# A two-layer hybrid decoder step: where the streamed weight chunks are dealt among the side tasks

## The edit

The order of the chunks and all arithmetic stay. In the second sample attention (n = 1) TensorE gets k-steps after each sample's product in place of whole chunks after some, and the other engines' splits are placed to suit. In the three convolutions ahead of the norms, the chunk that VectorE placed after each convolution now comes before its fourth tap, and ScalarE's chunk after each activation comes before it. The chunk behind the retention's inner scores becomes eight k-steps, and a chunk is placed after the second head of the delta rule's samples. One of the four chunks ahead of the RG-LRU's output is placed ahead of the third norm.

```diff
--- before.py
+++ after.py
@@ -859,14 +859,16 @@
 
                         pe.wait_ge(sem.qr_ok, base.qr_ok + 2 * n + 1)
                         to_rows(qhl, 0, (0, 2 * NB)).then_inc(sem.qr_mm, 1)
-                        deal(n, 10, 1)
+                        fill(10)
                         pe.wait_ge(sem.qr_ok, base.qr_ok + 2 * n + 2)
                         for b in range(NB):
                             if b >= 2:
                                 pe.wait_ge(sem.kv_used, base.kv_used + NB * n + b - 1)
                             pe.matmul(bb[:, b % 2, :], hi(pick)[:, b:b + 1].to_broadcast([2 * NB, P]), hi(qrow), start=True, stop=True)\
                                 .then_inc(sem.qb_mm, 1)
-                            deal(n, (0, 8, 8, 8, 8, 8, 8, 12)[b], int(b in (3, 5, 7)))
+                            fill(((0, 8, 8, 8, 8, 8, 8, 12), (0, 8, 8, 8, 8, 9, 8, 9))[n][b])
+                        if n:
+                            stream(4)
                         pe.wait_ge(sem.lx_ok, base.lx_ok + n + 1)
                         if n:
                             pe.matmul(bb[0:32, 2, 0:KS + 1], tb("rep_heads")[0:NB, :], maskrow, start=True, stop=True,
@@ -1036,7 +1038,10 @@
                                       start=True, stop=True)
                             mm = pe.matmul(bb[:, 2, h * P:(h + 1) * P], kk[:, h, P:NP], qq[:, h, P:NP], start=True, stop=True)
                         mm.then_inc(sem.pt_mm, 1)
-                        stream(1)
+                        if n:
+                            fill(8)
+                        else:
+                            stream(1)
 
                     def out_and_state(n, pt0, pt1, v0, v1, kz):
 
@@ -1146,7 +1151,7 @@
                                 mm = pe.matmul(bb[:, 2 + j, :], hi(ktok(n))[32 * j:32 * j + 24, h * P:(h + 1) * P], hi(vmask(n))[32 * j:32 * j + 24, :],
                                                start=True, stop=True)
                             mm.then_inc(sem.op_mm, 1)
-                            if h % 2 == 0:
+                            if h % 2 == 0 or m == 1:
                                 stream(1)
                             if m < 7:
                                 count()
@@ -1195,7 +1201,7 @@
                         mm.then_inc(sem.lru_mm, 1)
                         stream(1)
                     pe.wait_ge(sem.lru_act, base.lru_act + 2)
-                    stream(4)
+                    stream(3)
 
                     pe.wait_ge(sem.lru_o, base.lru_o + 1)
                     for h in range(NH):
@@ -1480,10 +1486,9 @@
                     stream(1)
                     eps = tb("eps")
                     for i, s in enumerate((GQ, GK, GV)):
-                        stream(1)
+                        stream(2)
                         ahead()
                         conv_out(i, s)
-                        stream(1)
                     stream(1)
                     act.wait_ge(sem.conv_act, base.conv_act + 3)
                     squares(1, H(GQ))
@@ -1506,13 +1511,14 @@
                         stream(1)
                     stream(1)
                     stream(1)
-                    stream(1 + NH + NH // 2)
+                    stream(2 + NH + NH // 2)
                     ahead()
                     act.wait_ge(sem.s_new, base.s_new + NH)
                     squares(3, H(GQ))
+                    stream(1)
                     roots(3, 1.0 / HD, eps[:, 1:2])
 
-                    stream(2 + 1 + 1 + 2 + 1 + NH + NH // 2)
+                    stream(2 + 1 + 2 + 1 + NH + NH // 2)
                     ahead()
                     act.wait_ge(sem.mean_ok, base.mean_ok + 1)
                     squares(4, H(RQ))
@@ -1540,7 +1546,7 @@
                     ahead()
                     act.wait_ge(sem.lru_b, base.lru_b + 1)
                     act.activation(lru(0), lru(0), ACT.Sqrt).then_inc(sem.lru_c, 1)
-                    stream(3)
+                    stream(2)
                     stream(1)
                     stream(2)
                     stream(7)
@@ -1835,7 +1841,10 @@
                         if n:
                             v(dve.tensor_tensor(kvprod.rearrange("p (b h) -> p h b", b=NB), H(DK)[:, :, NP:T], H(DQ)[:, :, NP:T], ALU.mult))
                         dve.tensor_copy(hi(qrow), bb[0:2 * NB, 0, :]).then_inc(sem.qr_ok, 1)
-                        stream(1)
+                        if n:
+                            ahead()
+                        else:
+                            stream(1)
                         for b in range(NB):
                             dve.wait_ge(sem.qb_mm, base.qb_mm + NB * n + b + 1)
                             dve.wait_ge(kv_in[b % NKV], kv_count(l, n, b))
@@ -1849,8 +1858,10 @@
                                 v(mm)
                             else:
                                 mm.then_inc(sem.lx_ok, 1)
-                            if b in ((1, 3, 5), (3, 5, 7))[n]:
+                            if b in ((1, 3, 5), (2, 4, 6, 7))[n]:
                                 stream(1)
+                            if n and b < 7 and b % 2 == 0 and b:
+                                ahead()
                         dve.wait_ge(sem.lx_ok, base.lx_ok + n + 1)
                         v(dve.memset(work[:, 0:528], 0.0))
                         dve.wait_ge(sem.lt_mm, base.lt_mm + n + 1)
@@ -1999,7 +2010,7 @@
                         out = tmps[i % 2]
                         ahead()
                         for k in range(4):
-                            if k == 2:
+                            if k == 2 or (k == 3 and i < 3):
                                 stream(1)
                                 ahead()
                             for c in range(CPS):
@@ -2105,7 +2115,7 @@
                         for j in (16, 48):
                             v(dve.tensor_tensor(hi(khl[:, :, j:j + NB]), ks, khl[:, :, 0:NB], ALU.subtract))
                         dve.tensor_tensor(prod(n).rearrange("p (h b) -> p h b", h=NH), ks, qs, ALU.mult).then_inc(sem.kq_ok, 1)
-                        stream(1 + n)
+                        stream(1)
                         dve.wait_ge(sem.qk_mm, base.qk_mm + n + 1)
                         v(dve.tensor_copy(qkb.rearrange("p h b -> p (h b)"), bb[:, 0, 0:NH * NB]))
                         dve.tensor_copy(hi(ktok(n)), bb[0:56, 1, :]).then_inc(sem.qk_ok, 1)
@@ -2209,7 +2220,7 @@
                     ahead()
                     v(dve.tensor_tensor(H(LX)[:, :, NP:T], lru(2)[:, :, NP:T], qT[:, :, 3:11], ALU.mult))
                     dve.tensor_tensor(H(LX)[:, :, NP:T], H(LX)[:, :, NP:T], lru(1)[:, :, NP:T], ALU.add).then_inc(sem.lru_o, 1)
-                    stream(2)
+                    stream(1)
                     dve.wait_ge(sem.lru_o, base.lru_o + 1)
                     dve.wait_ge(sem.stored, ready(l, LZ))
                     v(dve.tensor_tensor(H(LZ), H(LZ), H(LX), ALU.mult))
```

## The computation

```python
def mixer_layer(x, ...):
    (conv_in, gdn_z, ..., gate_pre) = split_in(x @ p['w_in'])      # one wide product for all branches
    conv_out, new_conv = causal_conv(conv_in, conv_buf, p['conv_w'], p['conv_b'])
    gq, gk, gv = jnp.split(jax.nn.silu(conv_out[..., :3 * BRANCH_W]), 3, axis=-1)
    lru_x = conv_out[..., 3 * BRANCH_W:]
    q_a = l2norm(heads(gq)) * HEAD_DIM ** -0.5                      # norm 1
    k_a = l2norm(heads(gk))                                         # norm 2
    o_a, new_gdn = gated_delta_chunked(q_a, k_a, heads(gv), g, beta, s_gdn)
    o_a = o_a * lax.rsqrt(jnp.mean(o_a * o_a, -1, keepdims=True) + NORM_EPS) * p['gdn_norm_w']   # norm 3
    ...
    o_b = dsa_attend(q_b, k_b, v_b, qi, ki, wi, pos)                # top-k keys, gathered, softmax
    o_c, new_ret = retention_chunked(q_c, k_c, heads(ret_v), s_ret) # then a group norm (norm 4)
    o_d, new_h = rglru(lru_x, r, ig, p['lru_lambda'], h_lru)
    y_e = mem_attend(heads(mem_q), mem_k, mem_v).reshape(...) * jax.nn.silu(mem_z)
    merged = sum(gates[:, :, n] * (ys[n] @ w_br[n]) for n in range(5))
    return layer_norm(DEEPNORM_ALPHA * x + merged @ p['w_out'], ...), states, rows
```

## Where the time went without the edit

| | before |
|---|---|
| median of 3 runs | 2928.69 us |
| the profiled execution, its time | 2929.16 us |
| its span | 2927.4 us |
| granted TensorE clock, mean | 0.979 |
| TensorE matmul busy | 2771.9 us, 95% |
| VectorE busy | 1734.6 us, 59% |
| ScalarE busy | 988.5 us, 34% |
| L711, L712, L713, the three matmuls of a k-step | 5312 each |
| L1614, VectorE split of a half chunk | 664 at 1210 ns |

### Profiler output for the unedited kernel

How to read it: one execution, slowest core, us unless ns; L and a number is a source line. 1 busy time by engine, 2 the same in 40 slices (tenths; PEclk the granted TensorE clock), 3 DMA queues, 4 the chain that set the end, 5 groups by cost and what they waited for, 6 DMA issues and landing times. The chain is left out here.

```text
span 2927.4 us, 50203 instructions
## 1 busy us (share of the span) xinstructions
PE 2771.9 (95%) x21654; PEld 2640.4 (90%) x21654; DVE 1734.6 (59%) x2649; ACT 988.5 (34%) x1330; POOL 177.9 (6%) x204
## 2 busy tenths in 40 slices
PE   8999989989999999999999999899899999999997
PEld 7998979979889898899999988899798998989997
DVE  1464577676765747455434746766767657564555
ACT  1433342223342332334224333322333423323342
POOL 0000000010000003100000110000000000031000
PEclk9999999999999999999999999999999999999998
DMA  6776554466656557666547764444666565576763
GB/s 207 191 210 185 158 136 109 126 169 162 169 148 178 145 152 214 194 177 197 159 138 200 205 191 139 125 117 135 156 175 170 152 178 144 158 221 185 209 168 115
DMA packets 832301, 487.87 MB, mean 167 GB/s; under 512 B 26132, under 2 KB 812820, under 8 KB 831602
## 3 DMA queue, kind: packets, MB, share of 16 engines
q1 hardware_dynamic: 810208, 411.98, 52.1%
q0 software_dynamic: 19840, 66.75, 7.3%
q10 hardware_dynamic: 2032, 5.93, 0.6%
HBM read 468.38 MB, written 16.47 MB: 166 GB/s over the span
## 5 line engine op out<-in xcount | busy, mean ns | idle before, releaser
L711 PE MATMUL mb<-xsplit,wsplit 128*128 128x264 f32 (+1 forms) x5312 | 1566.1, 295 | 27.6 <-DVE wsplit L1614 26.7
L712 PE MATMUL mb<-xsplit,wsplit 128*128 128x264 f32 (+1 forms) x5312 | 1518.2, 286 | 0.0
L713 PE MATMUL mb<-xsplit,wsplit 128*128 128x264 f32 (+1 forms) x5312 | 1517.1, 286 | 0.0
L711 PEld LDWEIGHTS mb<-xsplit,wsplit 128*128 128x128 f32 (+1 forms) x5312 | 1010.1, 190 | 61.2 <-issue 42.1
L712 PEld LDWEIGHTS mb<-xsplit,wsplit 128*128 128x128 f32 (+1 forms) x5312 | 1010.7, 190 | 3.7
L713 PEld LDWEIGHTS mb<-xsplit,wsplit 128*128 128x128 f32 (+1 forms) x5312 | 1004.9, 189 | 1.1
L1614 DVE TENSOR_TENSOR wsplit<-ring,wsplit 128x1024 fp32r<-128x1024 f32 (+2 forms) x664 | 777.1, 1210 | 229.2 <-ACT wsplit L1312 216.7
L1312 ACT ACTIVATE wsplit<-ring 128x1024 fp32r<-128x1024 f32 (+2 forms) x664 | 662.3, 1043 | 114.8 <-PE mb L713 73.1
L1354 ACT ACTIVATE gbuf<-mb 128x264 f32<-128x264 f32 x160 | 62.6, 391 | 809.0 <-PE mb L713 783.6
L1665 DVE TENSOR_TENSOR gbuf<-gbuf,mb 128x264 f32<-128x264 f32 x128 | 54.8, 428 | 360.8 <-PE mb L669 271.0
L669 PE MATMUL mb<-work,bring 128*128 128x264 f32 x1024 | 248.5, 385 | 0.0
(11 more groups left out here) (491 smaller groups left out, 2268.9 us busy)
## 6 DMA issues: line engine op xcount, KB each, us to landing
ring<-in_w_in_dram SPq DMA_DIRECT2D x592, 512.0 KB, 4.7
bring<-in_w_branch_dram SPq DMA_DIRECT2D x160, 256.0 KB, 3.4
ring<-in_w_out_dram SPq DMA_DIRECT2D x64, 512.0 KB, 4.4
ring<-in_w_mem_kv_dram SPq DMA_DIRECT2D x32, 512.0 KB, 3.6
work<-in_cache_mem_k_dram POOLq DMA_DIRECT2D x16, 512.0 KB, 6.2
work<-in_cache_mem_v_dram POOLq DMA_DIRECT2D x16, 512.0 KB, 5.5
work<-in_state_gdn_dram POOLq DMA_DIRECT2D x8, 512.0 KB, 5.1
out_s_gdn_dram<-work POOLq DMA_DIRECT2D x8, 512.0 KB, 4.4
```

The source lines that it names most:

```text
L711: pe.matmul(bank[0:n, 0:T], wh, ah, start=first, stop=False)
L712: pe.matmul(bank[0:n, 0:T], wh, al, start=False, stop=False)
L713: mm = pe.matmul(bank[0:n, 0:T], wl, ah, start=False, stop=last)
```

## Measured

New time over old: 0.9893, so faster.

| | before | after |
|---|---|---|
| median of 3 runs | 2928.69 us | 2897.73 us (2896.29 to 2900.08) |
| ratio to before, 95% interval | | 0.9893 (0.9873 to 0.9912) |
| the profiled execution's span | 2927.4 us | 2895.9 us |
| mean granted TensorE clock | 0.979 | 0.988 |
| TensorE busy, 21654 matmuls in both | 2771.9 us | 2754.0 us |

A forecast was written before the change was run, and what follows sets the result against it. The prediction took TensorE, busy for 95% of the span, to bound the kernel. Its terms, 8 + 7 + 4 - 4 = 15 us less, gave 2914 us, range 2904 to 2927.

The forecast's parts named there:

- the premise of the sum: Whole kernel: TensorE's streamed work stays as it is; only its standing still at side tasks' waits can change.
- The third norm: Wait for the top-k count, 5.5 us per layer: covered by a chunk, counted as 4 us per layer, 8 in all.
- the RG-LRU: At its output, one chunk fewer: about 2 us of new wait per layer, 4 us lost in all.
- The delta rule's samples: Third head's wait for the state rows' copy: 4.7 falls to about 1.2 us, 3.5 per layer, 7 in all.
- The second sample attention: Waits for the key products, 7.4 us: dealing by steps removes perhaps 4 us in all.
- The convolutions' moved chunks: Roundings moved within the convolutions: put at zero gain.
- The way to a slower kernel: VectorE releases norms and heads later, waits only move, the RG-LRU's loss stays: about 2934 us; chance of slower 0.07.

## Afterwards

### Why the prediction was wrong

The main cause of the outcome: the change removes short waits of TensorE, and a wait of this kind costs its length and then half-speed matmuls behind it. Of the 31.5 us between the two spans 13.6 us is waiting and 17.9 us is the same 21654 matmuls running at a higher average clock (mean granted clock 0.979 before, 0.988 after). Half of the TensorE time that left the half-speed spells (TensorE was busy 90.1 us at half clock before, 49.7 us after) is 20 us, an estimate near the 17.9 us measured. Filling two of the waits per layer of the kernel before with matmuls that nobody reads, with no part of the change, took 9.4 us (5.6 to 12.9) off, and the third norm's eight matmuls behind one of the waits (its sums) fell from 3.86 to 1.94 us.

- **The step that failed** is the premise of the sum: "What can change is the time in which TensorE stands still at a side task's wait". It priced no clock, although the trace of before could have told it: the third norm's eight sums took 3.86 us behind a wait of 5.51 us, and the fourth norm's, the same instructions behind no wait, 1.95 us.
- **As a sum of waits** the forecast was close: 15 us forecast, 13.6 us less idle time measured. That is partly luck, as its terms missed to both sides: idle time in the traces of the parts alone fell by 3.5 us where 7 were forecast, by 2.6 where 8 - 4 = 4 were, by 4.3 where 4 were and by 3.3 where none was.
- **The third norm** was to give 8 us by a chunk ahead of its sums, and the RG-LRU, which gives up that chunk, was to cost 4. The wait for the top-k count fell from 11.0 to 0.4 us, but 4 us of wait appeared behind the norm, and the RG-LRU cost 6.6 us. The prediction set a slack of 6 us at the RG-LRU's output against a chunk of some 8 us. On its way there TensorE waited 2.8 us for a split and ran a spell at half clock before; after, that wait is 1.2 us and no such spell stands there, so TensorE comes to the output earlier. No run shows that this makes the difference. In idle time this part is worth 2.6 us; a kernel with it alone took 7.9 us less (4.4 to 11.1), though the execution of it that was traced shows no gain in busy time.
- **The delta rule's samples**, with a chunk behind the second head, were to give 7 us; a kernel with this part alone took 8.2 us less. The third head's wait fell from 4.74 to 1.68 us, near the 1.2 that was reckoned from one chunk less one split. Idle time in total fell by only 3.5 us, and busy time by 7.7 us.
- **The second sample attention**, dealt by k-steps, was to give 4 us: with it alone the idle time fell by 4.3 us, and the kernel took 8.2 us less. The size of the wait was right; that the rest is the clock was not shown for this part by itself.
- **The convolutions' moved chunks** were put at zero; with them alone the kernel took 5.6 us less, of which 3.3 us is idle time. There TensorE waited 2.25 us in each layer for a weight split that VectorE did only behind the convolution, and VectorE had itself waited 1.78 us for ScalarE's rounding. With the convolutions' part alone no wait for a split over 1.4 us is left in this stretch. The wait was in the trace of before, within the 27 waits for a split, and went unread.
- **The way to a slower kernel** that the prediction named, waits that only move, happened in part (new waits behind the third norm and at the RG-LRU) and cost less than the removed ones.

The timeline of the kernel before at these places: the fourth norm's sums and the convolutions' wait on TensorE, and VectorE's split behind the convolution:

```profile
368.32 0.36 PE L711 MATMUL mb<-xsplit,wsplit 128*128 128x264 f32 x1 [2.25 <-DVE wsplit L1614]
...
788.41 1.95 PE L1017 MATMUL bb<-work,tab 128*128 128x264 f32 x8
```

```profile
366.95 2.36 DVE L1614 TENSOR_TENSOR wsplit<-ring,wsplit 128x1024 fp32r<-128x1024 f32 x2 [1.78 <-ACT wsplit L1312]
```

The Trainium skill, "TensorE: Matmul & The Clock Gate", in "HAM oscillation — how this bites in real kernels", prices such spells as the throttled time times the share of clock withheld. By that the estimate here is 0.021 x 2927.4 less 0.012 x 2895.9, about 27 us. The trace shows 17.9 us of busy time, less: part of a spell can lie inside the wait itself, as from 659 to 661.55 us at the third norm, where slow and fast cost the same. Such idle time in the spells (their length less TensorE's busy time, without the end of the kernel, where it has no work) is 105.8 - 90.1 = 15.7 us before and 51.2 - 49.7 = 1.5 us after, and half of the difference, 7 us, is most of what the estimate has too much.

### What to carry to other kernels

Where TensorE is the bound, as it was here at 95% busy, price a wait of a few microseconds by the trace on both sides of it: its length, and how much longer the same matmuls run behind it than elsewhere. Here moving streamed work into such waits paid about twice what the list of waits said: 13.6 us of waits were worth 31 us. And read the list for every line, the small many-times entries too: a gain that was forecast at zero sat in one.

### What the runs showed of the hardware

The same wait does not always bring the clock down. In the kernel after, TensorE waits 3.1 us for a split at the same place in both layers (from 987.5 and 2417.3 us); these are its stretches around it:

```profile
980.00:995.00 15.00, 11.91 (x92) 1.00 0.52 139
2415.00:2430.00 15.00, 11.90 (x66) 0.77 0.42 112
```

In the first layer the clock stays at 1.00, in the second it falls to 0.77 on average. In the kernel before it was the other way about: 0.77 in the first layer (995 to 1010 us) and 1.00 in the second (2440 to 2460 us). So one execution says little about a single wait, and executions of one program differ: with the convolutions' part alone, 11 executions had spans from 2915.0 us at a mean clock of 0.982 to 2927.2 us at 0.977. Effects of 5 to 8 us needed the many runs that they got.

The Trainium skill, "TensorE: Matmul & The Clock Gate", warns under "Seeing it yourself" that the trace's clock records have been seen to be unreliable. Here they agree with the matmuls: the third norm's eight sums take 3.86 us in a stretch granted 0.51 and 1.94 us in one granted 1.00.
